# Reordering decay exponentials, squares, norms and row scalings in the chunk slots of a hybrid SSD decoder step

## Chip, cores and metric

The kernel runs on all 8 cores of one Trainium2 chip, each core with one prompt of 2048 positions and 16 of the 128 one-position samples. The metric is the device time in microseconds of the slowest core; lower is better.

## The reference, cut to what matters

One decoder layer. The input is normed and projected, part of it goes through a chunked SSD scan (chunks of 128 positions), is gated, normed by group of 384 columns, and projected out; a convolutional FFN follows. The lines that the change touches compute the decay, the gate and the grouped norm:

```python
acum = jnp.cumsum(dtc * a.reshape(G, R), axis=2)
diff = acum[:, :, :, None] - acum[:, :, None]
decay = jnp.exp(jnp.where(causal, diff, -jnp.inf))      # 24 heads, 128 x 128 each, per chunk
cb = jnp.einsum('bclgn,bcsgn->bclsg', cc, bc)
mix = cb[..., None] * decay * dtc[:, :, None]
y_diag = jnp.einsum('bclsgr,bcsgrp->bclgrp', mix, xc)
...
y_ssd = y_ssd.reshape(bsz, T, SSD_WIDTH) * jax.nn.silu(z.astype(f32))
y_ssd = rmsnorm(y_ssd.reshape(bsz, T, SSD_GROUPS, SSD_WIDTH // SSD_GROUPS), ...)   # 4 groups of 384
x = x + jnp.concatenate([y_ssd, y_pool], axis=-1) @ w_out
hn = rmsnorm(x, norm2_w)
```

## The kernel before

The prompt's first half (everything up to the output projection) is staged in **slots**, `SLOTS = range(-4, NCH + 1)` with `NCH = 16` chunks of 128 positions. In slot c, chunk c's SSD part is computed, chunk c-1 is normed and transposed, chunk c-2 is projected out, the projections for the next tile of two chunks are made (ten blocks of 256 columns per slot, "taps"), and the RMSNorm of chunk c+4 is prepared (for c+4 of 16 and more, of the FFN's input). Slots -4 to -1 and 16 are fill and drain. Each engine has one hand-written list of calls, walked in order for every slot; a call that does not apply to a slot returns at once. Engines are held together by semaphores (`wait(e, signal, event)`). The FFN runs after the slots, from about 808 us, and is not touched.

What a slot does, as far as the change and the prediction speak of it:

- `decay_mm(c, k)` on TensorE, k = 0 to 5, makes the exponent of four heads in one of two PSUM banks (2 and 3, by k % 2). It waits for `decay_exp(c, k-2)`, which reads the same bank.
- `decay_exp(c, k)` on ScalarE (L1083, four activations of 128x128, called E0 to E5 here) writes `EM`, four buffers; `mix(c, k)` on VectorE (L1364) multiplies by CB; `ydiag_mm(c, k)` on TensorE (L822) uses it. E0 to E5, mix 0 to 5 and ydiag 0 to 5 follow one another by number.
- `y_off(c, b)` on VectorE (L1348) scales the state's contribution for columns b*512 on, `yadd_mm` (L805) adds it; `gated(c, b)` (L1391) multiplies by the gate in `zy` after ydiag 2b+1.
- `y_square(c-1, 0)` and `(c-1, 1)` on ScalarE (L1221, each an activation of 384 columns and a read of the accumulator), `y_square2` on VectorE for groups 2 and 3; `hn_square(c+4)` (L1153) of 1024 columns, which waits for the transfer of `xin`; `rstd(c)` (L1164 Ln, L1166 Exp) turns the five sums into scales. `y_scale(c-1, 1)` on ScalarE (L1179) and `y_scale2(c-1)` on VectorE (L1408, groups 0, 2, 3) apply them to `zy`; `y_transpose(c-1, 0)` (L855) waits for both.
- `group_tap(c, i)` on ScalarE (L1102 and L1105, or L1097) copies a projection block out of PSUM and frees the bank; `conv` on VectorE (L1382) runs on pairs of blocks; `group_silu` (L1131, L1120) follows. `gate_silu` (L1204) follows `gate_mm` (L750). `chan_tok` is L1140, `end_scales` L1071 (waited for by GpSimd's `decay_state`, L1643, which is followed by `weigh_x`, L1631, `xw`).
- In even slots tile-wide work is done: `exp_sums` (L1059), `end_scales`, a `chan_tok`. In odd slots `softplus` (L1187 to L1191).
- In slot 15 `sample_rstd` (L1250 to L1260) squares, norms and scales the samples' rows, which come back from DRAM by a transfer; `sample_transpose` (L959) waits for it and for the last `pool_scale_out` (L1231). `hn_scale(c+4)` is L1172, `hn_transpose` L888.

Activation tables are loaded automatically: a load (ACT_TABLE_LOAD) stands in front of the first activation whose function the active table lacks, and behind that activation's waits on semaphores. `silu_table` is a one-column activation that pulls the Silu load ahead in even slots:

```python
def silu_table(e, c):
    if is_chunk(c) and c % 2 == 0:
        e.activation(prime[:], eps_t[:], AF.Silu)
```

Of the kernel before, what the change touches and what calls it, by code (L numbers as in the profile page):

```python
# [8 lines left out]
AF = mybir.ActivationFunctionType  # L9
# [52 lines left out]
def build_pass(table):  # L62
# [71 lines left out]
    eps_t = sb(st, "eps_t", [128, 1])  # L134
# [536 lines left out]
    def is_chunk(c):  # L671
        return 0 <= c < NCH
# [51 lines left out]
    with nc.Block() as block:  # L724
# [325 lines left out]
            out_proj(e, NCH - 1, 0, 32)  # L1050


        def exp_sums(e, c):
            if c % 2 or not is_chunk(c):
                return
            t = c // 2
            s = sm[t % 2][:].rearrange("p a h -> p (a h)")
            wait(e, dt_dve, t, "nacum")
            e.activation(s, s, AF.Exp).then_inc(*ssd_act.did(t, "sm"))  # L1059

        def end_scales(e, c):

            if c % 2 or not is_chunk(c):
                return
            t = c // 2
            e.wait_ge(*ssd_act.after(t, "sm"))
            wait(e, ssd_pool, c - 3, "decay")
            for a in range(2):
                src = sm[t % 2][a * 64:(a + 1) * 64, 2, :].rearrange("p (j jj x) -> p j jj x", j=2, jj=2)
                dst = cdecH[t % 2][a * 64:(a + 1) * 64, :, :].rearrange("p j (jj r) -> p j jj r", jj=2)  # L1070
                m = e.activation(dst, src[:, :, :, 6 * a:6 * a + 6], AF.Copy)  # L1071
                m.then_inc(*ssd_act.did(t, "cdecH", 0) if a == 0 else ssd_act.did(t, "cdecH"))
# [101 lines left out]
        def y_scale(e, c, g):  # L1174
            if not is_chunk(c):
                return
            wait(e, norm_act, c + 1, "rstd")
            yg = zy[c % 2][:, g * 384:(g + 1) * 384]
            e.activation(yg, yg, AF.Copy, scale=ss[(c + 1) % 2][:, g:g + 1]).then_inc(*y_act.did(c, "yn"))  # L1179
# [12 lines left out]

        def silu_table(e, c):

            if is_chunk(c) and c % 2 == 0:
                e.activation(prime[:], eps_t[:], AF.Silu)

        def gate_silu(e, c, b):
# [72 lines left out]
        @block.scalar  # L1271
        def _(e):
            for c in SLOTS:
                exp_sums(e, c)
                decay_exp(e, c, 0)
                chan_tok(e, c - 1, 2 if c % 2 == 0 else None)
                group_tap(e, c - 1, 8)
                decay_exp(e, c, 1)
                group_tap(e, c - 1, 9)
                end_scales(e, c)  # L1280
                y_square(e, c - 1, 0)
                y_square(e, c - 1, 1)
                decay_exp(e, c, 2)
                group_tap(e, c, 0)
                hn_square(e, c + 4)
                rstd(e, c)
                if c == NCH - 1:
                    sample_rstd(e)
                decay_exp(e, c, 3)
                y_scale(e, c - 1, 1)  # L1290
                group_tap(e, c, 1)
                decay_exp(e, c, 4)
                decay_exp(e, c, 5)
                softplus(e, c)
                silu_table(e, c)
                if c % 2:
                    group_silu(e, c - 1, 6)
                    group_silu(e, c - 1, 7)
                gate_silu(e, c, 0)
                group_tap(e, c, 2)  # L1300
                group_silu(e, c, 0)
                group_silu(e, c, 1)
                pool_scale_out(e, c, 0)
                group_tap(e, c, 3)
                hn_scale(e, c + 4)
                gate_silu(e, c, 1)
                group_tap(e, c, 4)
                group_silu(e, c, 2)
                group_silu(e, c, 3)
                group_tap(e, c, 5)  # L1310
                group_silu(e, c, 4)
                gate_silu(e, c, 2)
                group_silu(e, c, 5)
                group_tap(e, c, 6)
                state_cast(e, c)
                group_tap(e, c, 7)
                pool_scale_out(e, c, 1)
                cb_copy(e, c + 1)
                chan_tok(e, c, c % 2)
                if c % 2:  # L1320
                    group_silu(e, c, 6)
                    group_silu(e, c, 7)
                if c == NCH:
                    tail_rows(e)
            for q in range(6):
                e.wait_ge(*tail_pe.after("state", q))
                e.wait_ge(*y_tr.after(NCH - 1, 2))
                e.activation(zy[1][:, q * 128:(q + 1) * 128], ps[:, 4 + q % 2, 0:128], AF.Copy).then_inc(*tail_act.did("state", q))
# [225 lines left out]
        @block.vector  # L1554
        def _(e):
            for h in range(H):
                m = e.tensor_scalar(diagD[:, h, :], ident[:], D_bc[:, h:h + 1], None, ALU.mult)
            m.then_inc(*init_dve.did())
            for c in SLOTS:
                chunk_scales(e, c)  # L1560
                y_off(e, c, 0)
                mix(e, c, 0)
                y_off(e, c, 1)
                mix(e, c, 1)
                state_step(e, c, 0)
                gated(e, c, 0)
                mix(e, c, 2)
                y_scale2(e, c - 1)
                y_off(e, c, 2)
                mix(e, c, 3)  # L1570
                residual(e, c - 2, 0)
                gated(e, c, 1)
                mix(e, c, 4)
                mix(e, c, 5)
                conv(e, c, (0, 1))
                state_step(e, c, 1)
                residual(e, c - 2, 1)
                if c == NCH:
                    sample_residual(e)
                gated(e, c, 2)  # L1580
                y_evict(e, c - 1, 0)
                y_evict(e, c - 1, 1)
                window_mean(e, c, 0)
                window_mean(e, c, 2)
                conv(e, c, (2, 3))
                state_add(e, c, 0)
                state_add(e, c, 1)
                y_evict(e, c - 1, 2)
                dt_split(e, c)
                conv(e, c, (4, 5))  # L1590
                state_step(e, c, 2)
                if c == NCH - 2:
                    sample_gated(e)
                hn_evict(e, c + 4, 0)
                window_mean(e, c, 1)
                window_mean(e, c, 3)
                hn_evict(e, c + 4, 1)
                dt_bias_add(e, c)
                dt_sums(e, c)
                b_evict(e, c)  # L1600
                conv(e, c, (6, 7))
                y_square2(e, c, 2)
                y_square2(e, c, 3)
                if c == NCH - 1:
                    sample_evict(e)
            residual(e, NCH - 1, 0)
            residual(e, NCH - 1, 1)
# [677 lines left out]
```

## Time and profile before

| | |
|---|---|
| time, median of 3 runs | 1318.39 us (1317.78 to 1320.91) |
| the profiled execution | 1317.09 us |
| its span, first to last instruction, slowest core (core 3) | 1315.4 us |
| spans of the 8 cores | 1307.6 to 1315.4 us |
| mean granted TensorE clock, by core | 0.952 to 0.960 of full speed |
| busy, share of the span | TensorE 83%, VectorE 69%, ScalarE 64%, GpSimd 35% |
| chunk slots 0 to 15 | about 182 to 772 us |
| slot 16 and drain | 772 to 808 us |
| FFN | 808 us to the end |

A share of busy time is a mean over stages. In the slots no engine is full all the time: each waits for the others at some places, and what sets a slot's length is which of these waits still stands when all the rest is done. In the rows, times are microseconds from the span's start, the engine's name stands ahead of the line of the kernel, and the bracket at the end holds how long the engine was idle before the instruction and what released it.

### The profile page before, as it was taken

The numbers are of one execution on the slowest core, as the hardware profiler recorded it, in microseconds if no ns is written. First come the engines' busy times: TensorE is split into PE (matmuls) and PEld (weight loads), VectorE is DVE, ScalarE is ACT, GpSimd is POOL, SyncE is SP. The second block draws the span as 40 slices with busy tenths as digits, with TensorE's granted clock in tenths as the row PEclk, the third lists the DMA queues.
The fourth block names the chain that finished last, engine by engine and source line by source line (L and its number), as shares of the span: only waits on it lengthen the run. The fifth ranks groups of instructions, "written<-read, shape, count | busy, mean of one in ns | idle before, by whom it ended". The sixth has DMA issues, their size and how long they took to land. (4 is left out here: it accounts for less than half of the span.)

```text
span 1315.4 us, 30282 instructions; the slowest of 8 cores (1307.6 to 1315.4 us)
## 1 busy us (share of the span) xinstructions
PE 1097.6 (83%) x8103; PEld 648.7 (49%) x8103; DVE 901.1 (69%) x1710; ACT 846.3 (64%) x1866; POOL 455.1 (35%) x935
## 2 busy tenths in 40 slices
PE   0251578898998989899998588999999999999996
PEld 0221455665666666666665343444444444445542
DVE  0034568788788888888787543993797499448962
ACT  1032677777787877777787424885688388657741
POOL 6003234344444344335334303850453065103300
PEclk9985899899998999999899889999999999999999
DMA  8993211121121212212216944962300310030002
GB/s 132 146 166 87 66 42 42 50 74 49 58 75 50 74 70 70 74 41 66 70 60 107 190 114 122 158 106 81 113 1 17 114 63 1 34 120 34 2 28 97
DMA packets 55882, 100.66 MB, mean 77 GB/s; under 512 B 8257, under 2 KB 35833, under 8 KB 55604
## 3 DMA queue, kind: packets, MB, share of 16 engines
q0 software_dynamic: 20832, 30.07, 15.9%
q1 hardware_dynamic: 34788, 67.58, 15.5%
q8 instruction: 70, 1.15, 0.4%
q10 hardware_dynamic: 96, 1.08, 0.3%
q14 instruction: 96, 0.79, 0.2%
HBM read 104.09 MB, written 25.76 MB: 99 GB/s over the span
## 5 line engine op out<-in xcount | busy, mean ns | idle before, releaser
L2173 PE MATMUL ps<-hnA,WA 128*128 128x512 bf16 x1408 | 309.6, 380 | 4.9 <-DVE hnA L1938 2.5
L1931 DVE SCALAR_TENSOR_TENSOR A<-R,vecB,A 128x512 f32<-128x512 f32 x352 | 243.5, 746 | 33.7 <-ACT A L2077 26.9
L2173 PEld LDWEIGHTS ps<-hnA,WA 128*128 128x128 bf16 x1408 | 136.2, 98 | 167.4 <-issue 8.1
L737 PE MATMUL ps<-hnA,WA 128*128 128x256 bf16 x1280 | 176.8, 285 | 37.0 <-ACT zy L1204 19.6
L1382 DVE SCALAR_TENSOR_TENSOR Acc<-Rst,vecA,Acc 128x256 f32<-128x256 f32 x384 | 166.5, 495 | 44.0 <-ACT Acc L1105 42.0
L2060 POOL COPY halo<-R 128x2 f32<-128x2 f32 x176 | 82.0, 466 | 279.7 <-ACT R L2076 274.1
L737 PEld LDWEIGHTS ps<-hnA,WA 128*128 128x128 bf16 x1280 | 124.8, 102 | 73.2 <-issue 49.7
L1986 PE MATMUL ps<-w_dn_sb,actT 128*128 128x512 bf16 x704 | 155.4, 379 | 1.5 <-DVE actT L1922 1.5
L2076 ACT ACTIVATE R<-ps 128x512 f32<-128x512 f32 x176 | 105.1, 597 | 52.9 <-PE ps L2173 39.5
L2077 ACT ACTIVATE A<-ps,vecB 128x512 f32<-128x512 f32 x176 | 136.1, 773 | 0.0
L1617 POOL COPY Rst<-halo 128x3 f32<-128x3 f32 x128 | 33.7, 264 | 270.7 <-DVE Acc L1382 255.2
L1986 PEld LDWEIGHTS ps<-w_dn_sb,actT 128*128 128x128 bf16 x704 | 68.6, 98 | 83.4 <-issue 4.3
L1083 ACT ACTIVATE EM<-ps,nacum 128x128 bf16<-128x128 f32 x384 | 107.7, 383 | 0.4 <-PE ps L772 0.2
L875 PE MATMUL ps<-WA,ycatS 128*128 128x512 bf16 x384 | 103.9, 395 | 0.1
L1364 DVE TENSOR_TENSOR EM<-EM,CBsb 128x512 bf16<-128x512 bf16 (+1 forms) x128 | 78.7, 636 | 28.7 <-ACT EM L1083 27.6
L750 PE MATMUL ps<-WA,hnA 128*128 128x512 bf16 x384 | 94.4, 390 | 0.2 <-ACT Acc L1105 0.2
L1948 DVE TENSOR_TENSOR WA<-ps,WA 128x512 f32<-128x512 f32 (+1 forms) x34 | 23.3, 690 | 103.4 <-DMA WA<-x2s 55.7
L770 PE MATMUL ps<-tri,dtA 128*128 128x128 bf16 x384 | 69.9, 221 | 26.0 <-ACT EM L1083 24.3
L2054 POOL COPY R<-halo 128x2 f32<-128x2 f32 x176 | 78.4, 445 | 1.0 <-POOL halo L2060 0.2
L1131 ACT ACTIVATE xc<-Acc,vecA 128x256 bf16<-128x256 f32 x96 | 45.0, 504 | 40.7 <-DVE Acc L1382 40.5
L1102 ACT ACTIVATE Rst<-ps 128x256 f32<-128x256 f32 x128 | 49.1, 383 | 32.9 <-PE ps L737 30.6
L771 PE MATMUL ps<-tri,dtA 128*128 128x128 bf16 x384 | 69.8, 221 | 0.0
(259 smaller groups left out, 1980.8 us busy)
## 6 DMA issues: line engine op xcount, KB each, us to landing
WA<-w_up POOLq DMA_DIRECT2D x10, 1024.0 KB, 17.0
xin<-x_p SPq DMA_DIRECT2D x16, 512.0 KB, 4.3
xres<-x_p SPq DMA_DIRECT2D x16, 512.0 KB, 5.1
x2s<-xres SPq DMA_DIRECT2D x16, 512.0 KB, 2.7
WA<-x2s SPq DMA_DIRECT2D x16, 512.0 KB, 3.6
y_p<-WA SPq DMA_DIRECT2D x16, 512.0 KB, 2.7
Hs<-st_ssm SPq DMA_DIRECT2D x48, 128.0 KB, 2.1
ssm_s<-Hs SPq DMA_DIRECT2D x48, 128.0 KB, 1.7
```

What stands on the lines that cost most here:

```text
L737: m = e.matmul(ps[:, bank, 0:T1], w_x_sb[:, kc, col:col + 128], hnT[t % 2][:, kc, :], start=kc == 0, stop=kc == 7)
L750: m = e.matmul(ps[:, bank, :], hnT[t % 2][:, kc, j * 128:(j + 1) * 128], w_z_sb[:, kc, b * 512:(b + 1) * 512], start=kc == 0, stop=kc == 7)
L875: m = e.matmul(ps[:, 6 + hh, :], lhs, w_out_sb[:, kc, hh * 512:(hh + 1) * 512], start=kc == 0, stop=kc == 15)
L1083: m = e.activation(EM[(6 * c + k) % 4][:, h % 4, :], ps[:, 2 + k % 2, (h % 4) * 128:(h % 4 + 1) * 128], AF.Exp, bias=nacum[t % 2][:, hj:hj ...
L1364: m = e.tensor_tensor(Mg, Mg, bc(CBsb[:, g, :].unsqueeze(1), [128, hi - lo, 128]), ALU.mult)
L1382: e.scalar_tensor_tensor(Acc[n % 6], Rst[n % 4][:, k:k + T1], cw(k, CONV_ORDER[n % 16]), Acc[n % 6], ALU.mult, ALU.add).then_inc(*conv_dve ...
L1931: e.scalar_tensor_tensor(At(half, fc), Rt(half, fc)[:, k:k + T2], fw(k, cc), At(half, fc), ALU.mult, ALU.add).then_inc(*up_dve.did(t, fc, ...
L1986: m = e.matmul(ps[0:n, b, :], actT[:, fc, j * 128:j * 128 + n] if j < SJ else actS[:, fc, :], w_dn_sb[:, fc, hh * 512:(hh + 1) * 512], sta ...
L2060: e.tensor_copy(halo2[:, cc, :], Rt(half, fc)[:, T2:T2 + 2]).then_inc(*up_pool.did(t, fc, half, "save"))
L2076: e.activation(Rt(half, fc)[:, 2:2 + T2], accp, AF.Copy).then_inc(*up_act.did(t, fc, half, "raw"))
L2077: e.activation(At(half, fc), accp, AF.Identity, scale=fw(2, cc), bias=fb(cc)).then_inc(*up_act.did(t, fc, half, "tap"))
L2173: m = e.matmul(ps[:, 2 * half + fc % 2, :].rearrange("p (a b) -> p a b", a=2), w_up_of(kc, cc), hnA[:, :, kc, :], start=kc == 0, stop=kc == 7)
```

## The change

- A new `exp_table(c)` at the head of each chunk slot's ScalarE list: one activation of one column with Exp, with no wait.
- `silu_table` runs in every chunk slot, odd ones and slot 15 too.
- On ScalarE, E2 and the tap 0 go ahead of the two `y_square`; E3 goes ahead of `hn_square` and `rstd`; tap 1 and E4 go ahead of `y_scale`, which now stands between E4 and E5; `sample_rstd` goes from ahead of E3 to behind E5.
- On VectorE, `y_scale2` goes from behind mix 2 to behind `residual(c-2, 0)`, ahead of gated 1.

```diff
+        def exp_table(e, c):
+
+            if is_chunk(c):
+                e.activation(prime[:], eps_t[:], AF.Exp)
+
...
-            if is_chunk(c) and c % 2 == 0:
+            if is_chunk(c):
                 e.activation(prime[:], eps_t[:], AF.Silu)
...
             for c in SLOTS:
+                exp_table(e, c)
                 exp_sums(e, c)
                 decay_exp(e, c, 0)
                 chan_tok(e, c - 1, 2 if c % 2 == 0 else None)
@@
                 decay_exp(e, c, 1)
                 group_tap(e, c - 1, 9)
                 end_scales(e, c)
+                decay_exp(e, c, 2)
+                group_tap(e, c, 0)
                 y_square(e, c - 1, 0)
                 y_square(e, c - 1, 1)
-                decay_exp(e, c, 2)
-                group_tap(e, c, 0)
+                decay_exp(e, c, 3)
                 hn_square(e, c + 4)
                 rstd(e, c)
+                group_tap(e, c, 1)
+                decay_exp(e, c, 4)
+                y_scale(e, c - 1, 1)
+                decay_exp(e, c, 5)
                 if c == NCH - 1:
                     sample_rstd(e)
-                decay_exp(e, c, 3)
-                y_scale(e, c - 1, 1)
-                group_tap(e, c, 1)
-                decay_exp(e, c, 4)
-                decay_exp(e, c, 5)
                 softplus(e, c)
                 silu_table(e, c)
@@
                 mix(e, c, 2)
-                y_scale2(e, c - 1)
                 y_off(e, c, 2)
                 mix(e, c, 3)
                 residual(e, c - 2, 0)
+                y_scale2(e, c - 1)
                 gated(e, c, 1)
```

## Rows read from the trace of the kernel before

**Rows 1.** Windows of core 3: busy us per engine, PEclk, DMA share, GB/s

```profile
519.00:558.00 39.00, 34.29 (x332) 24.43 (x329) 33.92 (x76) 30.07 (x78) 18.67 (x38) 1.00 0.22 80
...
594.00:633.00 39.00, 34.20 (x294) 23.77 (x292) 33.18 (x74) 28.33 (x77) 19.06 (x37) 0.92 0.22 77
...
735.00:773.00 38.00, 21.26 (x194) 13.63 (x192) 18.69 (x36) 19.36 (x56) 10.98 (x12) 0.82 0.95 170
```

**Rows 2.** Groups by line, ScalarE: busy us, mean ns, idle before

```profile
L1083 ACT ACT_TABLE_LOAD x8 | 10.3, 1283 | 4.6 <-PE ps L772 4.6
...
L1179 ACT ACTIVATE zy<-zy,ss 128x384 f32<-128x384 f32 x16 | 10.0, 626 | 0.1
...
L1196 ACT ACTIVATE prime<-eps_t 128x1 f32<-128x1 f32 x8 | 1.6, 203 | 0.1
...
L1164 ACT ACT_TABLE_LOAD x1 | 1.3, 1283 | 0.1
```

**Rows 3.** Timeline of ScalarE in an even slot (10)

```profile
557.29 1.28 ACT L1059 ACT_TABLE_LOAD   x1
558.59 0.32 ACT L1059 ACTIVATE sm<-sm 128x144 f32<-128x144 f32 x1
...
562.76 0.52 ACT L1221 ACTIVATE junk<-zy 128x384 bf16<-128x384 f32 x1
...
563.99 1.13 ACT L1083 ACTIVATE EM<-ps,nacum 128x128 bf16<-128x128 f32 x4
```

**Rows 4.** Timeline of TensorE, ydiag 3 in slots 2, 10 and 12

```profile
269.61 0.28 PE L822 MATMUL ps<-x_tok,EM 128*128 128x64 bf16 x4 [0.83 <-DVE EM L1364]
...
570.61 0.28 PE L822 MATMUL ps<-x_tok,EM 128*128 128x64 bf16 x4 [0.92 <-DVE EM L1364]
...
646.70 0.28 PE L822 MATMUL ps<-x_tok,EM 128*128 128x64 bf16 x4 [0.92 <-DVE EM L1364]
```

**Rows 5.** Timelines of VectorE and GpSimd in slot 10

```profile
564.49 2.95 POOL L1631 TENSOR_TENSOR xw<-x_tok,w 128x1536 bf16<-128x1536 bf16 x1
...
565.33 2.38 DVE L1364 TENSOR_TENSOR EM<-EM,CBsb 128x512 bf16<-128x512 bf16 x1
...
567.64 1.90 DVE L1408 TENSOR_SCALAR zy<-zy,ss 128x384 f32<-128x384 f32 x3
```

**Rows 6.** Timelines of an odd slot (9): VectorE, ScalarE, TensorE

```profile
523.80 2.45 DVE L1364 TENSOR_TENSOR EM<-EM,CBsb 128x256 bf16<-128x256 bf16 x2
...
530.94 0.38 ACT L1102 ACTIVATE Rst<-ps 128x256 f32<-128x256 f32 x1 [1.24 <-PE ps L737]
...
535.16 0.28 PE L822 MATMUL ps<-x_tok,EM 128*128 128x64 bf16 x4
...
537.78 0.60 ACT L1204 ACTIVATE zy<-ps 128x512 f32<-128x512 f32 x1 [1.01 <-PE ps L750]
...
541.79 2.07 DVE L1382 SCALAR_TENSOR_TENSOR Acc<-Rst,vecA,Acc 128x256 f32<-128x256 f32 x5 [0.88 <-ACT Acc L1105]
```

**Rows 7.** Timelines of VectorE and TensorE in slot 14

```profile
717.14 2.30 DVE L1408 TENSOR_SCALAR zy<-zy,ss 128x384 f32<-128x384 f32 x3
...
720.52 0.28 PE L822 MATMUL ps<-x_tok,EM 128*128 128x64 bf16 x4 [1.95 <-DVE EM L1364]
```

**Rows 8.** Timelines of ScalarE and TensorE in slot 15

```profile
749.11 1.06 ACT L1153 ACTIVATE junk<-xin 128x1024 bf16<-128x1024 f32 x1 [7.94 <-DMA xin<-x2s]
...
750.74 0.21 ACT L1166 ACTIVATE ss<-ss 128x5 f32<-128x5 f32 x1
...
756.49 1.09 ACT L1083 ACTIVATE EM<-ps,nacum 128x128 bf16<-128x128 f32 x4
...
757.72 0.27 PE L770 MATMUL ps<-tri,dtA 128*128 128x128 bf16 x1 [12.11 <-ACT EM L1083]
...
767.33 1.15 ACT L1172 ACTIVATE xin<-xin,ss 128x1024 f32<-128x1024 f32 x1
...
772.32 0.88 PE L959 MATMUL ps<-ident,Acc 16*128 16x16 f32 x12 [1.14 <-ACT ycatP L1231]
```

## The prediction, made before the changed kernel was run

> **What bounds the kernel now.** I read the windows first, then ScalarE's groups by line, then the timelines of all four engines through slots 10 (even), 9 (odd), 14 and 15, and last every idle stretch of TensorE in the slots. The windows say that an odd slot takes about 39 us and TensorE is busy for some 34 of them, at full clock in one and at 0.92 in another; slot 15 is another matter, 21 of 38 us busy [rows 1]. So the middle slots are near TensorE's own work and have only waits of a fraction of a microsecond to give, while slot 15 has one big hole. A wait is worth something only if what follows on TensorE follows closely, so for each wait I ask what would hold the engine next.
>
> **Even slots (2 to 12).** The order of TensorE stands at ydiag 3, which waits 0.92 us for mix 3 (0.83 in slot 2; six slots, 5.4 us together) [rows 4]. Why is mix 3 late? VectorE is held at mix 2, which takes 2.38 us where most take about 0.4, and comes free 0.3 us after GpSimd's `xw` ends: it is held off while `xw` runs [rows 5]. Then come three `y_scale2` in 1.90 us [rows 5], and only then y_off 2 and mix 3. The change takes `y_scale2` out of this place. What is late next is E3: before, it stood behind two squares, `hn_square` and `rstd`; now E2 starts where the first square stood, 562.76 instead of 563.99 [rows 3], and E3 comes behind the squares alone, more than a microsecond earlier than before. So mix 3 can be 1.9 us earlier and TensorE, ready 0.92 us before it, takes only 0.92. E2 itself buys nothing: mix 2 is bound by `xw`, not by E2.
>
> Against this stands the new one-column Exp. The table load itself only moves from `exp_sums` to it: 1.28 us, and the next activation follows 0.02 us behind [rows 3]; what is added is the activation, 0.20 us [rows 2]. ScalarE runs without a pause from there to `end_scales`, which GpSimd's `xw` waits for, and mix 2 ends with `xw`; so the 0.20 shifts the whole slot. Six slots: 5.4 - 6 x 0.2 = 4.2 us. Slot 0 has no `y_scale2` and pays its 0.2.
>
> The bounds of this term: `y_scale2` moved away is worth nothing if mix 3 runs into the next two GpSimd operations, which begin when `xw` ends; then TensorE gets back between 0 and 0.92 us. On the lower side E2 and the moved scaling, now clear of `xw`, could shave at most a further 0.3 each. Term: -1.2 to 6 us.
>
> Does the second half of the even slot follow? E5 now has `y_scale` ahead of it (0.63 us [rows 2]), but the rest of the list ahead of it is the same, so it ends about 0.2 later than before; ydiag 5 comes over a microsecond after E5, and behind it ScalarE and VectorE wait for TensorE anyway. It follows.
>
> **Odd slots (3 to 13).** Here the Exp load stands behind a wait for decay_mm; the eight such loads waited 4.6 us together [rows 2], 0.46 in slot 9. The prime has no wait, so the load runs during it and E0 comes about 0.46 - 0.20 = 0.26 us earlier. I give it nothing: mix 0 and mix 1 are again held by GpSimd, mix 1 for 2.45 us until `xw` ends [rows 6], and GpSimd's start hangs on the convolutions of the slot before, not on E0. TensorE is thus back in step at ydiag 1. Next, tap 1 waits 1.24 us for TensorE at 530.94 [rows 6]; `rstd` is finished at about 530.4 even though it is now behind E3 and the squares, so tap 1 is not later. Then E4, `y_scale`, E5: E5 is later by what `y_scale` puts in, 0.5 to 0.63. Who waits? Mix 5 and then ydiag 5, at 535.16 [rows 6]: mix 5 would now be done near 534.8, slack 0.35. VectorE's convolutions start 0.5 later, and before them lies a wait of 0.88 for a tap [rows 6]. `gate_silu` had 1.01 us of idle ahead of it [rows 6], against 0.63 and the new Silu prime's 0.20. All three covers hold, by 0.2 to 0.4 us. `y_scale2`, now in front of gated 1, waits for `rstd` until about 530.5 and ends at 531.6, just as ydiag 3, for which gated 1 waits, is done. Six slots at 0; bounds -0.3 (gain) to +0.6 (the whole of `y_scale` uncovered) each. Slot 1 is alike: 0.
>
> **Slot 14.** There are no taps. ydiag 3 waits 1.95 us, and `y_scale2` takes 2.30 [rows 7]. The wait goes as in the other even slots, and E2, which here is what mix 2 waits for, comes early enough for mix 2 to slip in before `xw`. Gain between 1.95 and 2.9; I take 2.4, less 0.2 for the prime: 2.2.
>
> **Slot 15.** Here is the largest term. ScalarE waits at `hn_square` 7.94 us for the transfer of `xin`, which starts at the square at 749.11; `rstd` ends at 750.95; then `sample_rstd` runs to 756.49, and only then E3 starts. TensorE idles 12.11 us for it [rows 8], and its clock falls (0.82 over the slot [rows 1]). After the change E3 runs during the wait for `xin`. After `rstd`: E4, `y_scale`, E5, about 1.0 + 0.5 + 1.1 = 2.6 us, to 753.5; `sample_rstd`, 756.49 - 750.95 = 5.5, to 759.1; the Silu load and prime, new in this slot, 1.28 + 0.20, to 760.6; `pool_scale_out` 0.75; `hn_scale` at 761.3 instead of 767.33 [rows 8]. So 6.0 us, and the chain behind it (`hn_transpose`, the second `pool_scale_out`, `sample_transpose` at 772.32 [rows 8]) has the same work. TensorE's ydiag 4 and 5 are done by then, near 756, with gated 1 behind `y_scale2` behind `rstd`, so the bound is ScalarE. If the chain behind is shorter too, as VectorE no longer has its backlog, it is 6.5; if TensorE's low clock costs more, 5. Slot 16's Ln needs a table load now (before, one such load in the whole kernel [rows 2]): 1.28, under 20 us of output projection.
>
> The Trainium skill ("ScalarE: Activation LUTs", section "What ACT_TABLE_LOAD costs") gives a switch about 2.66 us, 1.28 of load and 1.38 of drain. The trace does not agree here, as the activation behind the load begins at once [rows 3]. By that rule the added Silu load would leave 4.6 of slot 15's 6.0 us.
>
> **Sum.** 4.2 - 0.2 + 0 + 2.2 + 6.0 = 12.2 us. The profiled execution took 1317.09, its span 1315.4, the median of the runs is 1318.39. All of it lies ahead of the FFN, which is unchanged and whose start follows the slots. 1318.4 - 12.2 = 1306.2.
>
> **The rivals.**
> - *The even slots' wait moves on*: mix 3 falls behind GpSimd's next two operations, or ydiag 2 and the late mix 2 hold TensorE as long. For it: GpSimd has two operations right behind `xw`. Against: they end by about 569.4, and TensorE is ready only at 569.9. Then 4.2 is lost: 1310.4. Chance 0.2.
> - *E5 becomes the bound.* `y_scale` ahead of E5 and the primes come uncovered in the odd slots (and take back the even ones' gain): 14 slots x 0.63 = 8.8, with the even gain lost 13: 1319. From 0.4 us more of delay than I count the covers are gone. Chance 0.08.
> - *Slower, one mechanism: the table.* If the Exp prime loads a set that lacks Ln, `rstd` needs a second load in each of 16 slots, right ahead of E4: 16 x 1.28 = 20.5 us: 1306.2 + 20.5 = 1327. It decides from 0.76 us exposed per slot. Against: in the chunk slots before, an Exp also came first after the load, and Ln needed none [rows 2]. The Trainium skill ("ScalarE: Activation LUTs", section "Table sets: the hidden batching unit") lists a set that holds both and one with Exp alone. Chance 0.05.
> - *TensorE's clock.* Slots 9 and 11 have the same work and length but clocks of 1.00 and 0.92 [rows 1]; a busier engine may lose these dips, of about 1.5 us each by the difference in slot pairs' lengths, in six pairs. With half of them gone: 1301.7. Chance 0.12; new dips are in the forecast's range.
>
> **The numbers.** Forecast 0.55, in 1301 to 1310. The range of 1300 to 1315 holds it, the lost even slots and most of the clock's case, and leaves out E5 and the table. Within 0.3% is within 4 us, about what a measurement of this kernel can tell from no change. Faster: 0.55 + 0.2 + 0.1 = 0.85; same 0.09; slower 0.06.
>
> **What would show it.** In the profile after: the wait for mix ahead of ydiag 3 gone in even slots and mix 2 still about 2.4 us long; the wait for E ahead of TensorE's 12 us hole in slot 15 reduced to about 4, `sample_transpose` some 6 us nearer to `hn_square`; ACT_TABLE_LOAD all at the primes, two more in number, none for Ln but in slot 16; odd slots of unchanged length. I am wrong if odd slots grow, or if the transfer of `xin` lands later than it did.

## The result and the profile after

The changed kernel takes 1308.51 us in the median (1307.99 to 1310.57), the kernel before 1318.35 us (1317.78 to 1320.91). The ratio is 0.9925 [0.9907, 0.9942], 9.8 us less; the forecast was 12.2 less. The profiled execution took 1308.09 us. The page of the profile gives its span and the spread of the cores:

```profile
span 1306.4 us, 30308 instructions; the slowest of 8 cores (1295.8 to 1306.4 us)
```

To see where the time went I cut both traces into slots, each from ScalarE's copy of `CBsb` to the next one, and took the median over the eight cores. Slots 15 and 16 are one stretch, from slot 15's copy to the first matmul of the FFN.

| stretch | before | after | difference | forecast |
|---|---|---|---|---|
| slot 0 | 34.72 | 35.18 | +0.46 | +0.2 |
| slot 1 | 37.93 | 39.23 | +1.30 | 0 |
| even slots 2 to 12, sum | 218.99 | 214.13 | -4.86 | -4.2 |
| odd slots 3 to 13, sum | 228.52 | 230.22 | +1.70 | 0 |
| slot 14 | 30.73 | 27.45 | -3.28 | -2.2 |
| slots 15 and 16 | 74.89 | 70.67 | -4.22 | -6.0 |
| sum | | | -8.90 | -12.2 |

The FFN and the end take 507.4 us before and 507.6 after, so all of the gain lies in the slots. The table's sum comes from one profiled execution of each kernel and the 9.8 us from medians of all runs.

**Even slots.** The timelines of VectorE and TensorE in slot 10 of the kernel after (start us, us, engine, line, operation, out<-in, count, idle before), to be laid beside [rows 4, 5]:

```profile
562.18 2.38 DVE L1370 TENSOR_TENSOR EM<-EM,CBsb 128x512 bf16<-128x512 bf16 x1
...
565.09 0.41 DVE L1370 TENSOR_TENSOR EM<-EM,CBsb 128x512 bf16<-128x512 bf16 x1
...
566.02 1.06 DVE L1414 TENSOR_SCALAR zy<-zy,ss 128x384 f32<-128x384 f32 x3
```

```profile
564.71 0.28 PE L822 MATMUL ps<-x_tok,EM 128*128 128x64 bf16 x4 [0.62 <-DVE EM L1370]
...
566.37 0.28 PE L822 MATMUL ps<-x_tok,EM 128*128 128x64 bf16 x4
```

Mix 2 (first row) is as long as it was. Mix 3 (second) follows it after y_off 2 alone and is not held. ydiag 2 still waits, 0.62 us where it was 0.25 before; ydiag 3 (the last row) does not. The moved scalings take 1.06 us where they took 1.90 [rows 5]. They now start behind GpSimd's next two operations (L1682 and L1684, over at 566.0); before, they started at 567.64, as `xw` ended, and ran beside those two, which took from 567.40 to 568.99.

**Odd slots.** The windows show two lengths for the same work (start:end, length, busy us and count of TensorE, its weight load, VectorE, ScalarE, GpSimd, then the granted clock, the DMA share and GB/s); these are slots 5 and 11 of the kernel after:

```profile
363.36:401.41 38.05, 33.46 (x318) 23.71 (x316) 33.67 (x75) 28.87 (x78) 17.20 (x33) 1.00 0.21 65
...
587.13:626.45 39.32, 34.50 (x316) 24.32 (x314) 35.01 (x77) 28.88 (x78) 17.29 (x33) 0.97 0.23 66
```

The kernel before has both lengths too, 38.02 at clock 1.00 and 39.14 at 0.96. The short one has not moved. Of the 40 odd slots 3 to 11 on the eight cores, 20 were long before and 27 are long after, and in both kernels the long ones are exactly those in which a stretch was granted 1.2 GHz. Seven more long slots of 1.07 us over eight cores are 0.9 us per core. The long ones have also grown, from 39.11 to 39.27 on average, which is another 0.5. The mean over the cores rose by 1.3 us, the median, which the table has, by 1.7.

**Slot 15.** The timelines of ScalarE, TensorE and SyncE's queue in slots 14 and 15 of the kernel after, beside [rows 8]:

```profile
742.97 1.06 ACT L1158 ACTIVATE junk<-xin 128x1024 bf16<-128x1024 f32 x1 [7.08 <-DMA xin<-x2s]
...
744.75 1.14 ACT L1088 ACTIVATE EM<-ps,nacum 128x128 bf16<-128x128 f32 x4
...
747.27 0.51 ACT L1255 ACTIVATE junk<-Acc 16x384 bf16<-16x384 f32 x1
...
752.91 1.28 ACT L1201 ACT_TABLE_LOAD   x1
...
755.03 1.14 ACT L1177 ACTIVATE xin<-xin,ss 128x1024 f32<-128x1024 f32 x1
```

```profile
748.23 0.37 PE L822 MATMUL ps<-x_tok,EM 128*128 128x64 bf16 x4 [6.95 <-DVE EM L1370]
...
760.31 1.43 PE L959 MATMUL ps<-ident,Acc 16*128 16x16 f32 x12 [1.14 <-ACT ycatP L1236]
```

```profile
725.18 0.32 SPq L1798 DMA_DIRECT2D scr_y<-y_r  x1
...
732.48 0.32 SPq L1802 DMA_DIRECT2D Acc<-scr_y  x1
732.96 0.56 SPq L1783 DMA_DIRECT2D xin<-x2s  x1
```

`hn_square` (first row) still waits for the transfer of `xin`. E4 (second) now follows it directly and `sample_rstd` (third) comes after E5. From `hn_square` to `hn_scale` it is 12.06 us against 18.2 on the profiled core before, 17.56 in the median [rows 8]. `sample_transpose` takes 1.43 us here where it took 0.88. TensorE's hole of 12.11 us [rows 8] has become one of 6.95 us, ahead of ydiag 4. VectorE's timeline of the same stretch shows what ends it:

```profile
745.41 0.69 DVE L1439 TENSOR_TENSOR xres<-ps,xres 128x512 f32<-128x512 f32 x1 [7.75 <-DMA xres<-x_p]
746.02 1.07 DVE L1414 TENSOR_SCALAR zy<-zy,ss 128x384 f32<-128x384 f32 x3
747.00 0.68 DVE L1397 TENSOR_TENSOR zy<-ps,zy 128x512 f32<-128x512 f32 x1
747.60 0.82 DVE L1370 TENSOR_TENSOR EM<-EM,CBsb 128x256 bf16<-128x256 bf16 x3
```

Residual 0 waits for `xres`, the transfer behind `xin`; the scalings, gated 1 and the mixes (three merged in the last row) follow without a pause, and ydiag 4 starts at 748.23, during the mixes. SyncE's queue shows why `xin` is late. Its transfer is issued only at 732.96, right behind the load of `scr_y` at 732.48, and that load has to wait until the store to `scr_y`, issued at 725.18, has landed: 7.3 us between the two issues.

**Table loads.** The groups by line of ScalarE after (busy us, mean ns, idle before), beside the two kinds of load in [rows 2]:

```profile
L1056 ACT ACT_TABLE_LOAD x16 | 20.5, 1283 | 0.3
L1201 ACT ACT_TABLE_LOAD x16 | 20.5, 1283 | 0.3
L1169 ACT ACT_TABLE_LOAD x2 | 2.6, 1283 | 0.2
```

Each slot has one load at its Exp prime (L1056) and one at its Silu prime (L1201). The two at L1169 are those of `rstd` ahead of the first slot (start at 158.2 us) and in slot 16 (761.6 us). A second load for Ln in each of 16 slots, the slower rival, did not come.

### The profile page after: what moved, and what is told of

Its sections match the earlier page's. It is cut to its first block and busy times, and to the rows that moved or that the text cites. A ratio compares the mean times of both kernels' runs of the same rounds, so it can differ in the third digit from the quotient of the medians.

```text
span 1306.4 us, 30308 instructions; the slowest of 8 cores (1295.8 to 1306.4 us)
## 1 busy us (share of the span) xinstructions
PE 1097.6 (84%) x8103; PEld 648.9 (50%) x8103; DVE 897.0 (69%) x1710; ACT 851.7 (65%) x1892; POOL 453.0 (35%) x935
## 5 line engine op out<-in xcount | busy, mean ns | idle before, releaser
L737 PE MATMUL ps<-hnA,WA 128*128 128x256 bf16 x1280 | 174.7, 283 | 38.2 <-ACT zy L1209 20.2
L1088 ACT ACTIVATE EM<-ps,nacum 128x128 bf16<-128x128 f32 x384 | 110.5, 389 | 2.2 <-PE ps L822 1.5
L1992 PEld LDWEIGHTS ps<-w_dn_sb,actT 128*128 128x128 bf16 x704 | 68.7, 98 | 83.4 <-issue 4.4
L770 PE MATMUL ps<-tri,dtA 128*128 128x128 bf16 x384 | 68.4, 219 | 9.4 <-ACT EM L1088 7.9
L772 PE MATMUL ps<-negtri,identb 128*128 128x128 bf16 x384 | 68.4, 219 | 0.0
```

The costliest lines, as they stand in the source:

```text
L737: m = e.matmul(ps[:, bank, 0:T1], w_x_sb[:, kc, col:col + 128], hnT[t % 2][:, kc, :], start=kc == 0, stop=kc == 7)
L1088: m = e.activation(EM[(6 * c + k) % 4][:, h % 4, :], ps[:, 2 + k % 2, (h % 4) * 128:(h % 4 + 1) * 128], AF.Exp, bias=nacum[t % 2][:, hj:hj ...
L1992: m = e.matmul(ps[0:n, b, :], actT[:, fc, j * 128:j * 128 + n] if j < SJ else actS[:, fc, :], w_dn_sb[:, fc, hh * 512:(hh + 1) * 512], sta ...
```

## The experiments

Each was timed in five rounds beside the kernel before on the same chip. The ratios below are to the kernel before, so the changed kernel's 0.9925 is what the variants of it are to be held against. The lengths of stages come from one profiled execution of each kernel, and not all on one chip: the stretch ahead of slot 0 took 176.6 us in the kernel before and 179.0 in e1, which does not touch it, and slot 0 took 34.7 and 36.2. A difference of less than about a microsecond in a sum of stages is therefore no more than a hint.

**e1: the kernel before, with `sample_rstd` alone moved behind E5.** Tells whether slot 15's gain needs the new ScalarE order.

```diff
                 rstd(e, c)
-                if c == NCH - 1:
-                    sample_rstd(e)
 ...
                 decay_exp(e, c, 5)
+                if c == NCH - 1:
+                    sample_rstd(e)
                 softplus(e, c)
```

> The kernel before with one edit: sample_rstd behind E5 in slot 15, all else in the old order. Theory (the gain is made of separate parts, one of which is this place): in slot 15, E3, y_scale, E4 and E5 run for about 3.6 us behind rstd instead of behind sample_rstd, TensorE's idle stretch of 12 us shrinks by the 5.5 us of sample_rstd, hn_scale comes at an unchanged distance behind hn_square, but TensorE's ydiag 4 and 5 and what hangs on them come earlier only as far as ScalarE allows; I expect 1 to 4 us less than before (1314 to 1317), since ScalarE's own list up to hn_scale is not shorter. Rival (all of slot 15's gain is this move): about 4 us or more less, 1314 or below.

Measured: 0.9955 [0.9937, 0.9973], 5.9 us less. From slot 15's copy to the FFN it is 71.0 us, against 74.89 before and 70.67 in the changed kernel; `hn_square` to `hn_scale` is 12.57 us. The even slots stay at 219.0. So this one move, alone, gives 3.9 us where the whole change gives 4.2 in slots 15 and 16. Slot 14 is 29.48 us in e1 against 30.73, but lengths of 29.5 and 30.7 stand side by side over the cores of the kernel before, so I do not count this as its work. My own expectation for the run was too small, and the other theory's number was right.

**e2: the changed kernel, with `sample_rstd` left between `rstd` and tap 1.** The counterpart.

```diff
                 rstd(e, c)
+                if c == NCH - 1:
+                    sample_rstd(e)
                 group_tap(e, c, 1)
 ...
                 decay_exp(e, c, 5)
-                if c == NCH - 1:
-                    sample_rstd(e)
```

> The changed kernel, with sample_rstd kept between rstd and tap 1, so that only E3 is ahead of the wait for xin in slot 15. Theory of separate parts: the even slots and slot 14 keep their 6 us, slot 15 loses part of its gain: hn_scale comes 12 us behind hn_square as in the changed kernel when ScalarE alone counts, and later if TensorE, now waiting for E4 and E5 behind sample_rstd, holds pool_scale_out: 1309 to 1313. Rival (slot 15 is worth nothing in the end because DMA and clock take it back): 1308.5, the same as the changed kernel.

Measured: 0.9934 [0.9916, 0.9952], 1.2 us more than the changed kernel by the ratios, with intervals that overlap. The stage is 72.51 us, which is 2.4 less than before and 1.8 more than in the changed kernel. The 2.4 us are what the rest of the change gives without `sample_rstd`'s move; E3 ahead of `hn_square`, in the time of the wait for `xin`, is the part of it that the prediction named, but no run moved E3 alone. `hn_square` to `hn_scale` is 14.94 us, not the 12 of the changed kernel: the expectation's second case. As e1 has nearly all the gain without the rest, the two ways lead in large part to the same microseconds: 3.9 and 2.4 alone, 4.2 together.

**e3: the kernel before, with `y_scale2` alone moved on VectorE.**

```diff
                 mix(e, c, 2)
-                y_scale2(e, c - 1)
                 y_off(e, c, 2)
                 mix(e, c, 3)
                 residual(e, c - 2, 0)
+                y_scale2(e, c - 1)
```

> The kernel before with one edit: y_scale2 behind residual 0 on VectorE. Theory (the even slots' gain is this edit): E3 ends in the trace before at 568.5 in slot 10, where y_off 2 would end at 568.5, so mix 3 is only just not held by E3; the wait of 0.92 ahead of ydiag 3 goes nearly whole, without the cost of the primes: 4.5 to 5.5 us in the six even slots, 1 to 2 in slot 14, nothing in slot 15: 1311 to 1313. Rival (E2 and E3 earlier on ScalarE make the gain, the VectorE edit only follows): 1316 to 1318, and ydiag 3 still waits 0.7 or more for mix 3.

**e5: the changed kernel, with `y_scale2` left in its old place.**

```diff
                 mix(e, c, 2)
+                y_scale2(e, c - 1)
                 y_off(e, c, 2)
                 mix(e, c, 3)
                 residual(e, c - 2, 0)
-                y_scale2(e, c - 1)
```

> The changed kernel with y_scale2 kept in front of y_off 2. Theory: rstd is now later by 1 to 2 us in each slot, and y_scale2 waits for it in front of y_off 2 and mix 3; in odd slots mix 3 comes about 2 us later than before and TensorE stands at ydiag 3 for 1 to 1.5 us, in even slots the old 0.9 stays: 6 odd slots x 1.2 = 7 us and 5 us of lost even gain above the changed kernel: 1318 to 1322. Rival (ScalarE's order makes the gain): within 2 us of the changed kernel, 1308 to 1311.

Measured: e3 0.9942 [0.9921, 0.9963], e5 1.0009 [0.9993, 1.0024]. The even slots take 213.5 us in e3 and 220.0 in e5, against 218.99 and 214.13; slot 14 takes 27.74 and 31.0 against 30.73 and 27.45. The even slots' gain in e3 is 5.5 us, as expected, and slot 14's 3.0, more than the 1 to 2 that I had put. One line on VectorE has all of the even slots' gain and nearly all of slot 14's. ScalarE's new order has none of it: ydiag 2 waits 0.25 us in the kernel before and in e3, and about 0.6 in each run with the new order. In e5 it also costs in the odd slots. VectorE's timeline of e5, slots 9 and 10:

```profile
532.74 1.14 DVE L1414 TENSOR_SCALAR zy<-zy,ss 128x384 f32<-128x384 f32 x3 [1.55 <-ACT ss L1171]
...
572.41 1.14 DVE L1414 TENSOR_SCALAR zy<-zy,ss 128x384 f32<-128x384 f32 x3 [0.89 <-ACT ss L1171]
```

With E2 and E3 ahead of it, `rstd` (L1171) comes later, and `y_scale2` at its old place waits 1.55 us for it in the odd slot and 0.89 in the even one. The short length of the odd slots rises from 38.0 to between 38.2 and 38.4, and slot 13 takes 37.4 against 36.2. The odd slots as a sum are only 1.0 us above the changed kernel's (231.2 against 230.2), not the 7 that I had expected, as 12 of 40 are long instead of 27; most of e5's loss is in the even slots (5.9) and slot 14 (3.55). The new ScalarE order therefore needs the new VectorE order, while the reverse isn't so.

**e4: the changed kernel, with no Exp prime, and with the Silu prime in even slots only, as before.**

```diff
             for c in SLOTS:
-                exp_table(e, c)
                 exp_sums(e, c)
 ...
-            if is_chunk(c):
+            if is_chunk(c) and c % 2 == 0:
                 e.activation(prime[:], eps_t[:], AF.Silu)
```

> The changed kernel without exp_table and with silu_table in even slots alone, as before. Theory (the primes buy nothing): the 0.1 to 0.2 us per even slot come back, the odd slots stay at 38.0 or 39.1 us because GpSimd's xw holds mix 1, slot 15 saves 1.5 us of load and prime behind sample_rstd: 1 to 3 us less than the changed kernel, ratio to before 0.990 to 0.992. Rival (the loads pulled ahead are part of the gain): E0 is 0.3 later in eight odd slots and TensorE follows, 2 to 3 us more than the changed kernel, ratio 0.994 or above.

Measured: 0.9922 [0.9904, 0.9939], the same as with them. Without the primes `hn_square` to `hn_scale` is 1.24 us shorter (10.82), as the Silu load leaves this path. Slot 1 is 38.2 at its shortest against 38.7. Slots 15 and 16 take 68.7 against 70.7. Against these stand more long odd slots, 35 of 40 against 27, and a short length of 38.2: the odd slots are 2.3 us longer in sum. The even slots are 0.5 us longer, not 0.6 to 1.2 shorter as expected, so the 0.2 us per even slot that the prediction charged for a prime did not come back when it was taken out. In the changed kernel the primes buy nothing in sum that the measurement tells.

**e6: the changed kernel, with SyncE issuing `xin` and `xres` of slot 15 before it waits for `scr_y`.** The three lines below stood at the end of slot 14.

```diff
                 if is_chunk(c - 2):
                     rows_in(e, c - 2)
+                if c == NCH - 1:
+                    e.wait_ge(*y_rows.after())
+                    wait(e, chan_act, NT1 - 1, CONV_ORDER[15])
+                    e.dma_start(out=y_tok, in_=scr_y).then_inc(*end_ld.did("y"))
```

> The changed kernel with the transfers of the samples' rows issued behind those of xin and xres in slot 15: on SyncE's queue xin no longer waits for the round trip of scr_y (about 7 us). Theory: what is left of slot 15's hole is the transfer of xin, late because of the queue's order: xin is issued about 6 us earlier, hn_square starts 4 to 6 us earlier, and as sample_rstd now waits for its own rows, 3 to 5 us are left of it: ratio to before 0.988 to 0.990. Rival (the w_up transfers hold xin, whenever it is issued): hn_square starts at the same place, ratio 0.9925 as the changed kernel.

Measured: 0.9886 [0.9872, 0.9900], 5.1 us less than the changed kernel. Slots 15 and 16 take 64.53 us against 70.67, and the copy to `hn_square` 9.78 against 16.79. SyncE's queue and ScalarE's timeline of e6 on core 2:

```profile
728.54 0.32 SPq L1802 DMA_DIRECT2D scr_y<-y_r  x1
729.01 0.42 SPq L1783 DMA_DIRECT2D xin<-x2s  x1
...
736.16 0.32 SPq L1789 DMA_DIRECT2D Acc<-scr_y  x1
```

```profile
739.13 1.07 ACT L1158 ACTIVATE junk<-xin 128x1024 bf16<-128x1024 f32 x1
...
743.45 0.51 ACT L1255 ACTIVATE junk<-Acc 16x384 bf16<-16x384 f32 x1
```

`xin` is now issued 0.5 us behind the store and lands 9.0 us later, with the round trip of `scr_y` beside it and not ahead of it, and `hn_square` waits for nothing. TensorE's hole of 6.95 us is gone; the longest wait of this core in the slot is now 4.10 us, for `hn_scale`. The rest of the hole was a place in SyncE's queue, not the length of the transfer.

**e8: the changed kernel, with `y_scale` behind E5.**

```diff
                 decay_exp(e, c, 4)
-                y_scale(e, c - 1, 1)
                 decay_exp(e, c, 5)
+                y_scale(e, c - 1, 1)
```

> The changed kernel with y_scale behind E5. Theory (the covers of E5 hold in slots 2 to 13): those slots do not change, and only slot 1, where TensorE waits for mix 4 and mix 5 directly, gets about 0.5 us shorter (38.7 to 38.2 us): within 1 us of the changed kernel, ratio 0.992 to 0.993. Rival (E5 sets the odd slots' second half): odd slots 0.4 to 0.5 shorter each, 37.5 or 38.6 instead of 38.0 or 39.1, ratio 0.990 or below.

Measured: 0.9903 [0.9889, 0.9917], 2.8 us less than the changed kernel by the medians, more than the 1 us that I had allowed; the two intervals overlap. Slot 1 is 0.7 us shorter at its shortest (38.0). The odd slots are shorter by only 0.1 (37.9 and 38.9), with more of the long ones (35 of 40). Slots 15 and 16 take 69.57 against 70.67. That E5's cover had failed in slot 1 is shown by this; in the middle it mattered by a tenth of a microsecond per slot.

**e9: the changed kernel, with `gate_silu` 2 ahead of `group_silu` 4 in odd slots.** TensorE's timeline had its largest waits of an odd slot at the end, for this gate and for the copies behind it. This is the changed kernel:

```profile
546.45 1.03 PE L737 MATMUL ps<-hnA,WA 128*128 128x256 bf16 x8 [1.86 <-ACT zy L1209]
...
548.86 1.86 PE L737 MATMUL ps<-hnA,WA 128*128 128x256 bf16 x8 [0.89 <-ACT Acc L1110]
```

The second group, the same eight matmuls, takes 1.86 us where the first takes 1.03. It begins behind two waits, 1.86 and 0.89 us, and the granted clock is 0.50 from 548.7 to 552.1. The waits alone do not make a slot long, though. Slot 3 of the same core has the same two and is short (38.04 us at a clock of 1.00):

```profile
323.93 1.03 PE L737 MATMUL ps<-hnA,WA 128*128 128x256 bf16 x8 [1.86 <-ACT zy L1209]
...
326.33 1.03 PE L737 MATMUL ps<-hnA,WA 128*128 128x256 bf16 x8 [0.89 <-ACT Acc L1110]
```

```diff
-                group_silu(e, c, 4)
                 gate_silu(e, c, 2)
+                group_silu(e, c, 4)
```

> The changed kernel with gate_silu 2 ahead of group_silu 4 on ScalarE, so that its bank is free for TensorE's group_mm 7, which waits 1.8 us in odd slots. What it tests: odd slots have two lengths, 38.0 and 39.1 us; the longer ones have a stretch at the lower clock behind the waits of 1.8 and 0.9 us at their end. Theory (low clock follows the waits): with the first wait gone, the 39.1 us slots become rare, and the odd slots lose another fraction: 3 to 8 us less than the changed kernel, ratio 0.987 to 0.990. Rival (the end of an odd slot is VectorE's, and the wait only moves to the next block; the dips stay): ratio 0.992 to 0.993 and as many long slots as before.

Measured: 0.9875 [0.9859, 0.9891]. The short length falls from 38.0 to 37.4; the odd slots take 225.07 us in sum, 5.1 less. The lengths now lie all the way from 37.4 to 38.9, 16 of the 40 above 38.0. The time at 1.2 GHz has not gone, it has moved: over slots 2 to 13 a core has 12.4 us of it on average against 12.5 in the changed kernel, 5.5 instead of 9.2 of them in odd slots. So the shorter order is shown, and fewer dips in all are not. The wait hasn't gone altogether either. TensorE's timeline of e9 at the same place:

```profile
541.17 0.38 PE L938 MATMUL ps<-mT,pw 128*128 128x256 bf16 x2 [1.89 <-DVE mT L1512]
...
542.18 1.87 PE L737 MATMUL ps<-hnA,WA 128*128 128x256 bf16 x8 [0.63 <-ACT Acc L1110]
```

It has moved to `pool_proj` behind VectorE's window mean (L1512), and here too the eight matmuls behind it take 1.87 us. What turns one slot into a long one, with the same waits as its short neighbour, I have not separated.

**e10: the changed kernel, with the edits of e6, e8 and e9, and no Silu prime in slot 15.**

```diff
-            if is_chunk(c):
+            if is_chunk(c) and c != NCH - 1:
                 e.activation(prime[:], eps_t[:], AF.Silu)
```

> The changed kernel with four more edits: xin and xres issued ahead of the samples' rows, y_scale behind E5, gate_silu 2 ahead of group_silu 4, and no Silu prime in slot 15. Theory (the parts are in different places and add): 6 us of slot 15 from the queue's order, 1.3 from the Silu load, 2 from y_scale, 5 to 6 from gate_silu, less what the wait for the samples' own rows takes back, 1 to 3: 11 to 14 us less than the changed kernel, ratio to before 0.982 to 0.984. Rival (slot 15 is then held by the samples' rows and the odd slots by VectorE alone, so that the edits overlap): ratio 0.986 or above.

**e11: the kernel before, with e1's and e3's moves and the edits of e6 and e9.** ScalarE's order of decay blocks and squares, and the table loads, are the old ones.

> The kernel before with y_scale2 behind residual 0, sample_rstd behind E5, xin ahead of the samples' rows and gate_silu 2 ahead of group_silu 4; ScalarE's order of decay blocks, squares and norms and the table loads are the old ones. Theory (the moves of E2, E3, E4 and the primes buy nothing of their own in the middle slots): even slots as short as in the changed kernel, odd ones too, slot 15 about 3 us longer than in the run with all edits, since E3 stands behind the wait for xin: ratio 0.984 to 0.987. Rival (E3 ahead of hn_square is needed for mix 3 in even slots): even slots 0.4 us or more longer, ratio 0.989 or above.

Measured: e10 0.9789 [0.9773, 0.9805], 1292.67 us, the fastest of all; e11 0.9825 [0.9806, 0.9844], 1297.14 us. Both lie below the range that was expected: e10 is 17.9 us less than the changed kernel by the ratios, not 11 to 14. In e10 the even slots take 212.04 us, the odd ones 224.86, slots 15 and 16 62.99. The same stretches of e11 take 212.54, 226.90 and 62.68. So slots 15 and 16 of e11 are not 3 us longer, as I had expected: with `xin` issued early, E3's old place behind `hn_square` costs nothing that shows. The biggest difference is slot 13, 35.33 against 37.46 us (36.01 in the kernel before), and VectorE and GpSimd show where it comes from. First e10, then e11, both in slot 13:

```profile
659.34 0.43 DVE L1370 TENSOR_TENSOR EM<-EM,CBsb 128x512 bf16<-128x512 bf16 x1 [0.63 <-ACT EM L1088]
...
659.38 3.01 POOL L1637 TENSOR_TENSOR xw<-x_tok,w 128x1536 bf16<-128x1536 bf16 x1
```

```profile
660.37 2.77 POOL L1631 TENSOR_TENSOR xw<-x_tok,w 128x1536 bf16<-128x1536 bf16 x1
...
660.68 2.74 DVE L1364 TENSOR_TENSOR EM<-EM,CBsb 128x512 bf16<-128x512 bf16 x1 [0.99 <-ACT EM L1083]
```

In e10 mix 0 starts 0.04 us ahead of `xw` and takes 0.43; in e11 it starts 0.31 behind it and takes 2.74, until `xw` ends, and TensorE's ydiag 1 waits 1.63 us. It is the same on all eight cores. E0 comes 0.3 us later in e11 because its Exp load stands behind the wait for decay_mm, where e10 has the prime. So what e10 gains here is the Exp prime's earlier E0, which the prediction gave nothing, and not the new order of E2 to E4, which all stand behind it. It pays only in the runs with `gate_silu` 2 moved, where `xw` starts 4.52 us behind the copy of `CBsb`; in the kernel before and the changed one it starts at 4.84, and mix 0 is ahead of it with the prime (4.32) and without (4.58 to 4.67). This is read from the traces; no run takes the Exp prime alone out of e10. Over all slots 2.6 us of the 4.5 between the medians are placed; the rest I leave open.

## Why the prediction was nearly right, and where it was not

**Even slots: the mechanism right, the charge for the prime not shown.** Forecast -4.2, measured -4.9. The wait of ydiag 3 went, mix 2 stayed at 2.38 us behind `xw`, and mix 3 was not caught by GpSimd's next operations, so the rival "the wait moves on" fell. e3 and e5 show that `y_scale2`'s place did it. E2's earlier start bought nothing, as argued. The 0.2 us per slot taken off for the Exp prime has no run behind it: without the primes (e4) the even slots were 0.5 us longer, not 1.2 shorter. What there is against the gain is 0.36 us more of wait at ydiag 2, which stands in every run with ScalarE's new order, e4 too, and in none with the old one. In all, the new order takes 0.6 us of the 5.5 that e3 has, close to what stages can tell.

**Odd slots: the covers held, the clock did not.** The short length is 38.0 us before and after, so the steps on E0, tap 1, E5 and `gate_silu` come out at the forecast's 0. What missed is that I left new dips to the range: seven more of 40 slots were long ones and the long ones grew, and the sum rose by 1.7. "I am wrong if odd slots grow" was one of my signs, and by the sum they did. The rival on TensorE's clock, which had fewer dips, went the other way. It also rested on a misreading: slots 9 and 11 of [rows 1] do not have the same length. The two windows are both 39 us wide, but the slots took 38.02 and 39.14, so the dip that I put at about 1.5 us is in this pair 1.1. Whether the change caused the new dips is not shown, as the count goes from 12 to 35 over the experiments without following the size of the edit.

**Slot 1: wrong.** "Slot 1 is alike: 0" should have been about +1. TensorE's timeline of slot 1 after:

```profile
230.03 0.28 PE L822 MATMUL ps<-x_tok,EM 128*128 128x64 bf16 x4 [1.56 <-DVE EM L1370]
...
231.50 0.37 PE L822 MATMUL ps<-x_tok,EM 128*128 128x64 bf16 x4 [1.19 <-DVE EM L1370]
```

These are ydiag 4 and 5, and the same two waits were 1.18 and 0.69 us before, where ydiag 5 of slot 9 had none [rows 6]. In slot 1 TensorE was already waiting for the last mixes, so there was no slack of 0.35, and what was put ahead of E4 and E5 came on top. It is the mechanism of "E5 becomes the bound", in one slot out of 14. e8 took 0.7 us of it back, and e4, which has no primes, 0.5, both by the shortest over the cores. Slot 0's +0.46 holds the prime's 0.20 and some scatter; its shortest over the cores went from 34.55 to 34.65.

**Slot 14: under-sized.** Forecast -2.2, measured -3.3. VectorE's, GpSimd's and TensorE's timelines of slot 14 after, beside [rows 7]:

```profile
707.74 0.74 DVE L1370 TENSOR_TENSOR EM<-EM,CBsb 128x512 bf16<-128x512 bf16 x1
...
709.98 1.40 DVE L1370 TENSOR_TENSOR EM<-EM,CBsb 128x512 bf16<-128x512 bf16 x1 [0.36 <-ACT EM L1088]
...
711.91 2.47 DVE L1414 TENSOR_SCALAR zy<-zy,ss 128x384 f32<-128x384 f32 x3
```

```profile
708.16 2.94 POOL L1637 TENSOR_TENSOR xw<-x_tok,w 128x1536 bf16<-128x1536 bf16 x1
...
712.02 1.37 POOL L1666 TENSOR_TENSOR SA<-V 128x270 f32<-128x270 f32 x2
```

```profile
711.53 0.28 PE L822 MATMUL ps<-x_tok,EM 128*128 128x64 bf16 x4 [0.67 <-DVE EM L1370]
...
715.52 0.28 PE L822 MATMUL ps<-x_tok,EM 128*128 128x64 bf16 x4 [1.11 <-DVE EM L1370]
```

Mix 2 did slip in before `xw` (0.74 us, first row). Mix 3 is now the one that `xw` holds: it takes 1.40 us and comes free 0.3 us after `xw` ends, and so TensorE's wait at ydiag 3 (711.53) is 0.67 in place of 1.95, not nothing as I had it. The scalings take 2.47 us beside GpSimd's next operations (L1666). The gain is larger all the same. Slot 14 was 29.5 us on three cores before and 30.7 on five. The shorter form is 2.0 us above the length after, close to the forecast, and the rest is the longer form gone; what makes the two forms is open. e1 changes nothing on VectorE and had the shorter form in its median too (29.48).

**Slots 15 and 16: the largest term, over-sized by 1.8.** Forecast -6.0, measured -4.2. The step to `hn_scale` is right within half a microsecond: `hn_square` to `hn_scale` shrank by 5.5 in the median; the 6.0 was read from a core whose stretch was 0.6 above it. What failed is "the chain behind it has the same work", at the same price. `hn_scale` to `sample_transpose` went from 4.99 to between 4.98 and 5.65 us over the cores. `sample_transpose` to the FFN took 35.3 to 35.7 before; after, it takes 35.5 to 35.8 on four cores and 36.6 to 37.3 on the other four. Those four had 9 to 10 us at 1.2 GHz in this stretch, the rest and all cores before 6.8 to 7.6. A weight load of `sample_transpose` took 216 ns on six cores, where the low clock had set in ahead of it, and 136 on two. The bound "if TensorE's low clock costs more, 5" named it and was still too small. The reading that E3's place made the gain is only half of it, since e1 gets nearly all from `sample_rstd`'s place.

**The price of a table load: nearly right.** The one load in slot 15 that the change adds costs 1.24 us with its prime (e4), against 1.28 + 0.20 in the sum. The Trainium skill ("ScalarE: Activation LUTs", section "What ACT_TABLE_LOAD costs") gives a switch about 2.66 us, and the trace does not agree: the activation behind the load started 0.02 us after its end, in the kernel after (752.91 + 1.28, next at 754.21) as before [rows 3].

**My list of signs** held for ydiag 3, mix 2, the loads, the odd slots' short length and `sample_transpose`, which came 5.9 us nearer to `hn_square` on the profiled cores. It did not hold for the odd slots' sum. It missed on the hole in slot 15, 6.95 us instead of about 4. I had counted its end by ScalarE's blocks alone, while on VectorE mix 4 stands behind residual 0, which waited 7.75 us for `xres`, and behind the scalings that the change put there.

Of 12.2 us forecast, 0.7 more came in the even slots and 1.1 more in slot 14. 1.8 less came in slots 15 and 16, 1.7 in the odd slots and 1.6 in slots 0 and 1: 12.2 + 1.8 - 5.1 = 8.9. The misses of 5.1 us one way were in part made up by 1.8 the other way, and that part of the forecast's nearness is luck.

## What to carry to other kernels

When a change reorders two engines, cost each engine's moves alone: here one line on VectorE and one on ScalarE had nearly all of the gain, and the rest of the new order did nothing or needed one of them. A part that is worth nothing now can be worth something when a neighbour moves: the Exp prime gained its 2 us in slot 13 only once `gate_silu` stood elsewhere. Slack that is read in a slot in the middle must be read again in the first and the last slots, where fewer neighbours give cover. When a transfer is late, read its issue in the queue before its duration: a wait for a round trip through DRAM, ahead of an unrelated load on the same queue, cost more than any order of the computing engines gave back in that slot.

## What the runs showed of the hardware

- **A slot has two lengths.** The same odd slot takes 38.0 us at a granted clock of 1.00 or 38.9 to 39.6 at 0.95 to 0.97, in the kernel before, the changed one, e1, e2 and e3, often on all cores at the same slot. In these kernels every long one has a stretch at 1.2 GHz and no short one has. At 0.50 eight matmuls took 1.86 us in place of 1.03. The waits ahead of them (1.86 and 0.89 us) were the same in a short slot of the same core, so they do not decide it alone. The number of long slots goes from 12 to 35 of 40 over the kernels from before to e8. Eight long slots more are 1 us per core, as much as many of these edits are worth, so it has to be counted before a small difference is read as the edit's own. How far the count scatters between executions of one kernel was not seen, as there is one profile of each.
- **VectorE waits while GpSimd's large operation runs.** A product of 0.41 us takes 2.38 under `xw` and ends with it, and three scalings take 2.47 us beside GpSimd's L1666 in slot 14, 1.90 beside its two short operations in slot 10 before, and 1.06 clear of them after. Who starts first matters: mix 0 of slot 13 took 0.43 us when it started 0.04 us ahead of `xw` and 2.74 when it started 0.31 behind. The Trainium skill ("SBUF — State Buffer", section "Who interferes with whom") says that a VectorE instruction with two inputs in SBUF contends with a GpSimd instruction that reads SBUF, and the products under `xw` agree with it. So moving a short VectorE operation out of such a stretch frees it, and another can take its place.
- **A transfer behind a round trip is late.** A store to DRAM and the load that waits for it kept SyncE's queue for 7.3 us from issue to issue, and `xin` was issued only then. Issued between the two, it let `hn_square` start 7.0 us earlier (e6).
